# Shift of the first norm as two extra columns and a bias, six in-tiles ahead of the shift units, and r spread by one product per norm

## The edit

The first norm's shift is no longer added to `h`. It is kept as two more columns of `h` (`XC:XC + 2`, one for each stream), so a product of in-weights with these columns gives what the shift adds to every column of the output. For in-tiles 6 to 29 the two columns ride in the same matmuls, and ScalarE (or VectorE) takes them from the result as a bias. In-tiles 0 to 5 are computed without them, ahead of the shift units; once the shift is there, 96 matmuls of two columns (6 tiles x 8 x high and low) give their biases, `in_bias`. Their weight slots are held until then. The order of units becomes scale 0-3, in 0-1, scale 4-7, in 2-3, shift 0-3, in 4-5, shift 4-7, in 6 and on, and keys and values take the places of in-tiles 4 and 5, queries those of 6 to 9. The number of units multiplied whole falls from six to two, and other units get their low part on VectorE. ScalarE's reads of in-tiles that have two streams are split, as each stream has its own bias.

In every norm the diagonal of r is one operation instead of two, and r is spread by one product of up to 400 columns instead of four. At the end the products with r go to PSUM instead of back to SBUF, in three pairs of tiles on VectorE; GpSimd takes two tiles instead of one.

```diff
--- before.py
+++ after.py
@@ -75,7 +75,8 @@
 
 
 def unit_stream():
-    order = [("ada", part, k) for part in (1, 0) for k in range(KD)] + MAIN[:OUTER]
+    scale, shift = ([("ada", part, k) for k in range(KD)] for part in (1, 0))
+    order = scale[:GROUP] + MAIN[0:2] + scale[GROUP:] + MAIN[2:4] + shift[:GROUP] + MAIN[4:OUTER] + shift[GROUP:]
     first, late = OUTER, 0
...
@@ -94,18 +95,24 @@
 PAIRS = UNITS // 2
 
 
-WHOLE = [UNIT[name] for name in (("ada", 1, 0), ("ada", 1, 4), ("ada", 0, 0), ("ada", 0, 2), ("ada", 0, 4), ("ada", 0, 6))]
+WHOLE = [UNIT[name] for name in (("ada", 1, 0), ("ada", 1, 4))]
...
     held, slot, before = [None] * SLOTS, {}, {}
     for u in SPLIT:
-        s = min(range(SLOTS), key=lambda n: -1 if held[n] is None else held[n])
+        s = min(range(SLOTS), key=lambda n: -1 if held[n] is None else freed(held[n]))
         slot[u], before[u], held[s] = s, held[s], u
...
         if part < 2:
-            return (part, k) not in ((1, 6), (0, 3))
+            return (part, k) in ((1, 1), (1, 2), (1, 3), (1, 7), (0, 2), (0, 3), (0, 5), (0, 6), (0, 7))
         return k % (2 if part == 5 else 4) == 1
     if kind == "in":
-        return n[0] in (0, 3, 5)
+        return n[0] == 5
...
+K_TILE, V_TILE, Q_TILE, GATE_TILE = 4, 5, 6, 14
 MIX = TILE["mix_att", 0]
 BY_VECTOR = [kind in ("mix_att", "mix_conv", "gate", "up") or (kind == "in" and n in [v for _, v in GLU_TILES])
...
 ROOT = {"pre": 4, "var": 3, "post": 1, "ffn": 1, "end": 3}
@@ -160,7 +167,7 @@
 SWISH, PRODUCT = (3, 4, 3, 4), 1
 SCORE_BANK, AV_BANK, PT_BANK = 4, 6, 7
 CONV_BANK = (3, 5)
-FIRST_RING = (5, 4, 0, 1, 2, 6)
+FIRST_RING = (0, 5, 1, 4, 2, 6, 7)
 IN_RING = (0, 1, 2)
...
-    for first, ring in ((MIX + KD, RING), (MIX, MIX_RING), (OUTER, IN_RING), (0, FIRST_RING)):
+    for first, ring in ((MIX + KD, RING), (MIX, MIX_RING), (OUTER + 1, IN_RING), (0, FIRST_RING)):
         if t >= first:
             return ring[(t - first) % len(ring)]
...
-            return slice(G0 if any(t in pair for pair in GLU_TILES) else M0, XC)
+                return slice(0, end)
+            return slice(G0 if any(t in pair for pair in GLU_TILES) else M0, end)
 
         def unit_ahead(t):
 
-            return UNIT[TILES[t]] + min(LEAD, FIRST_LEAD + t)
+            return UNIT[TILES[t]] + min(LEAD, FIRST_LEAD + t) if t >= OUTER else UNIT[TILES[OUTER]] + FIRST_LEAD + t
 
         def ada_columns(part, k0, k1):
             if 2 <= part < 5:
                 return ada_late[:, part - 2, k0:k1, :].rearrange("p k n -> p (k n)")
             if part == 5:
...
 
         def quarters(kind):
             _, n, width = NORMS[kind]
-            return [min(c * width, n - width) for c in range(4)], n, width
-
-
-        Y_VECTOR, Y_POOL = ((0, 2), (2, 4), (4, 6), (6, 7)), (7,)
+            return [c * width for c in range(4)], n, width
+
+
+        Y_VECTOR, Y_POOL = ((0, 2), (2, 4), (4, 6)), (6, 7)
+        Y_BANKS = (5, 0, 5)
...
@@ -601,6 +623,10 @@
             def ada_product(u):
 
                 _, part, k = STREAM[u]
+                group = (1 - part) * (KD // GROUP) + k // GROUP if part < 2 else 0
+                if group > 0 and k % GROUP == 0:
+
+                    pe.wait_ge(mod_ready, group)
...
@@ -636,21 +662,15 @@
 
             def spread(kind):
 
-                at, n, width = quarters(kind)
-                for c in range(4):
-                    if c % 2 == 0:
-
-                        pe.wait_ge(diag_ready, 2 * NORMS[kind][0] + 1 + c // 2)
-                    ins = pe.matmul(psum[:, ROWS[kind], at[c]:at[c] + width], ones[0:width, :],
-                                    diag[0:width, c, 0:width], start=True, stop=True)
-                ins.then_inc(rstd_ready, 1)
+                _, _, width = NORMS[kind]
+                pe.wait_ge(diag_ready, NORMS[kind][0] + 1)
+                pe.matmul(psum[:, ROWS[kind], 0:4 * width], ones[0:width, :], diag[0:width, 0:4 * width], start=True,
+                          stop=True).then_inc(rstd_ready, 1)
                 if kind == "end":
 
                     pe.wait_ge(mod_ready, MODS_EARLY + 3)
-                    for c in range(4):
-                        ins = pe.matmul(psum[:, ADA_LATE, at[c]:at[c] + width], ones[0:width, :],
-                                        diag[0:width, c, 0:width], start=True, stop=True)
-                    ins.then_inc(row_mm, 1)
+                    pe.matmul(psum[:, ADA_LATE, 0:4 * width], ones[0:width, :], diag[0:width, 0:4 * width], start=True,
+                              stop=True).then_inc(row_mm, 1)
 
 
             onehot, rel = const("onehot"), const("rel")
...
@@ -662,17 +682,20 @@
                                         onehot[:, 127 - wd:127 - wd + CHUNK], rel, start=True, stop=True)
                 ins.then_inc(bias_mm, 1)
 
-            def first_tiles(tiles, k0, k1):
-
-                for t in tiles:
-                    u = UNIT[TILES[t]]
-                    if k0 == 0:
-                        wait_low(pe, u)
-                    cols = in_columns(t)
-                    ins = split_product(tile_out(t, cols.stop - cols.start), u, range(k0, k1), h, k0, cols,
-                                        k0 == 0, k1 == KD)
-                    if k1 == KD:
-                        ins.then_inc(mm, 1)
+            def first_features(t, k0, k1):
+
+                u, cols = UNIT[TILES[t]], in_columns(t)
+                if k0 == 0:
+                    wait_low(pe, u)
+                for k in range(k0, k1):
+                    pe.wait_ge(h_ready, k + 1)
+                    ins = split_product(tile_out(t, cols.stop - cols.start), u, [k], h, k, cols, k == 0, k == KD - 1)
+                if k1 == KD:
+                    ins.then_inc(mm, 1)
+
+            def ada_products(part, k0, k1):
+                for k in range(k0, k1):
+                    ada_product(UNIT["ada", part, k])
 
             pe.wait_ge(consts_in, 16)
...
@@ -682,19 +705,36 @@
 
 
 
-            for k in range(KD):
-                if k == 1:
-                    spread("pre")
-                ada_product(UNIT["ada", 1, k])
-            for k in range(KD):
-                if k % 2 == 0 and k > 0:
-
-                    pe.wait_ge(mod_ready, k // 2)
-                ada_product(UNIT["ada", 0, k])
-            for k in range(KD):
-
-                pe.wait_ge(h_ready, k + 1)
-                first_tiles(range(1), k, k + 1)
+            ada_product(UNIT["ada", 1, 0])
+            spread("pre")
+            ada_products(1, 1, GROUP + 1)
+            for t in (0, 1):
+                first_features(t, 0, GROUP)
+            ada_products(1, GROUP + 1, KD)
+            first_features(2, 0, GROUP)
+            for k in (4, 5):
+                for t in (0, 1):
+                    first_features(t, k, k + 1)
+            first_features(3, 0, GROUP)
+            for k in (6, 7):
+                for t in (0, 1):
+                    first_features(t, k, k + 1)
+            for t in (2, 3):
+                first_features(t, GROUP, KD)
+            ada_products(0, 0, GROUP)
+            first_features(4, 0, KD)
+            ada_products(0, GROUP, GROUP + 2)
+            first_features(5, 0, KD)
+            ada_products(0, GROUP + 2, KD)
+
+            pe.wait_ge(shift_ready, 2)
+            for t in range(OUTER):
+                u, at = UNIT[TILES[t]], IN_BIAS_COL + 4 * t
+                for k in range(KD):
+                    for a in (w_hi, w_lo):
+                        ins = pe.matmul(psum[:, IN_BIAS, at:at + 4], a[:, SLOT[u], k, :], h[:, :, k, XC:XC + 2],
+                                        start=k == 0 and a is w_hi, stop=k == KD - 1 and a is w_lo)
+            ins.then_inc(in_bias_mm, 1)
 
...
@@ -768,16 +808,13 @@
                 whole_tile(t, u, h, in_columns(t)).then_inc(mm, 1)
                 late_products(u)
 
-            for t in range(1, MIX):
+            for t in range(OUTER, MIX):
                 if t == ITEM_TILE:
 
-                    pe.wait_ge(read_act, reads(V_TILE))
+                    pe.wait_ge(read_act, reads(Q_TILE + 3))
                     for v in range(OUTER):
                         pe.wait_ge(read_dve if BY_VECTOR[v] else read_act, reads(v))
                     item_scores(0, 0)
-                if t == 4:
-
-                    pe.wait_ge(bias_read, 1)
                 in_tile(t)
...
@@ -938,47 +975,70 @@
             root("pre")
 
 
-            for g in range(EARLY):
-                high_parts(UNIT["ada", 0, 2 * g + 3] if g < EARLY - 1 else UNIT["in", 0])
-                act.wait_ge(hx_ready, g + 1)
-                act.activation(h[:, 0, 2 * g:2 * g + 2, S0:XC], hx[:, 2 * g:2 * g + 2, S0:XC], ACT.Copy)\
-                   .then_inc(h_hi, 1)
-                for k in (2 * g, 2 * g + 1):
-                    act.activation(h[:, 0, k, 0:S0], hx[:, k, 0:S0], ACT.Identity, bias=mod[:, 0, k, 0:1])\
-                       .then_inc(h_hi, 1)
+            def scaled_high(k0, k1):
+                for k in range(k0, k1):
```

(159 more changed lines are left out.)

55 lines of the change are left out of this document (34 added, 21 removed).

## The program it belongs to

```python
def modulate(x, shift, scale):
    return x * (1 + scale[:, None, :]) + shift[:, None, :]
...
def encoder_layer(x, c, ...):
    mod = jax.nn.silu(c) @ w_ada + b_ada                      # 6 * 1024 values per stream
    sh1, sc1, gt1, sh2, sc2, gt2 = jnp.split(mod, 6, axis=-1)
    h = modulate(rms_norm(x, g_pre_mix), sh1, sc1)
    q, k, v, glu_a, glu_b, gate_att, gate_conv = jnp.split(h @ w_in, IN_SPLITS, axis=-1)
    att, new_k, new_v = window_attention(...)                 # window 128, grouped queries, sinks, T5 bias
    y_att = att @ w_o_attn
    glu = glu_a * jax.nn.sigmoid(glu_b)
    dw, new_conv = causal_dwconv(glu, conv_hist, conv_w, conv_b)   # 31 taps, 512 channels
    y_conv = jax.nn.silu(layer_norm(dw, ln_g, ln_b)) @ w_pw
    merged = jax.nn.sigmoid(gate_att) * y_att + jax.nn.sigmoid(gate_conv) * y_conv
    x = x + gt1[:, None, :] * rms_norm(merged @ w_out, g_post_mix)
    h2 = modulate(rms_norm(x, g_pre_ffn), sh2, sc2)
    g_conv, new_ffn = causal_dwconv(h2 @ w_gate, ffn_hist, ffn_conv_w, ffn_conv_b)   # 3 taps, 2816 channels
    f = (jax.nn.gelu(g_conv, approximate=True) * (h2 @ w_up)) @ w_down
    x = x + gt2[:, None, :] * rms_norm(f, g_post_ffn)
    return x, new_k, new_v, new_conv, new_ffn
```

## Where the time went without the edit

| | before |
|---|---|
| time, median of 2 runs | 453.93 us (452.19 to 455.67) |
| the profiled execution | 454.14 us; span of its slowest core 452.3 us (all cores 440.6 to 452.3) |
| busy share of the span: PE, PEld, DVE, ACT, POOL | 90%, 74%, 71%, 58%, 54% |
| one high part on ScalarE (128 x 1024) | 1055 ns, x148 |
| one low part on GpSimd, on VectorE | 2294 ns, x106; 1536 ns, x48 |
| HBM read | 86.14 MB, 194 GB/s over the span |
| chain that ended last | PE 53%, DVE 23%, ACT 10%, DMA 9%, issue 4% |

### Its profile

The page is one execution under the profiler, slowest core; times in us unless marked ns, Lnnn a source line. Parts: engine busy times, 40 slices in busy tenths (PEclk is TensorE's granted clock), DMA queues, the critical chain, the costliest instruction groups (busy, mean ns, idle before and its releaser), DMA issues.

```text
span 452.3 us, 9535 instructions; the slowest of 8 cores (440.6 to 452.3 us)
## 1 busy us (share of the span) xinstructions
PE 408.1 (90%) x3773; PEld 336.1 (74%) x3773; DVE 322.0 (71%) x732; ACT 263.0 (58%) x555; POOL 243.9 (54%) x117
## 2 busy tenths in 40 slices
PE   4789999995999997996978989999999999999893
PEld 4789677674778885884867768688888888887773
DVE  2776869588798997779677778677777788232405
ACT  2545878582657755962674566777777666733110
POOL 1021599995465996495483076766666543322001
PEclk9999999997899999996995999999999999999995
DMA  7989698686254688555758007655556555145002
GB/s 222 321 256 314 251 308 283 239 269 246 94 187 143 232 278 276 191 201 201 253 163 305 1 12 286 262 188 185 187 187 193 191 204 199 55 188 132 1 1 99
DMA packets 15197, 88.23 MB, mean 195 GB/s; under 512 B 3216, under 2 KB 4496, under 8 KB 4912
## 3 DMA queue, kind: packets, MB, share of 16 engines
q1 hardware_dynamic: 15008, 87.47, 56.9%
q10 hardware_dynamic: 144, 0.14, 0.1%
HBM read 86.14 MB, written 1.54 MB: 194 GB/s over the span
## 4 chain that ended last, share of the span: by engine, by line
PE 53%; DVE 23%; ACT 10%; DMA 9%; issue 4%; SPq 0%; DVEq 0%; ACTq 0%
PE banks L587 46%; DMA raw<-in_w 6%; ACT w_hi L906 6%; DVE w_lo L1152 4%; DVE banks L1360 4%; DMA xres<-in_x 2%; PE banks L717 2%; DVE banks L1408 1%; DVE banks L1620 1%; PE banks L644 1%; PE banks L633 1%; PE banks L617 1%; ACT h_words L1086 1%; DVE banks L1641 1%; PE banks L607 1%
## 5 line engine op out<-in xcount | busy, mean ns | idle before, releaser
L569 POOL TENSOR_TENSOR w_lo<-raw,w_hi 128x1024 bf16<-128x1024 f32 x106 | 240.7, 2294 | 171.5 <-ACT w_hi L906 171.4
L587 PE MATMUL banks<-h_words,w_hi 128*128 128x276 f16 (+3 forms) x1184 | 222.1, 290 | 5.3 <-DVE w_lo L1152 3.1
L906 ACT ACTIVATE w_hi<-raw 128x1024 f16<-128x1024 f32 x148 | 151.8, 1055 | 43.4 <-DMA raw<-in_w 43.4
L587 PE MATMUL banks<-h_words,w_lo 128*128 128x276 f16 (+3 forms) x592 | 171.0, 289 | 0.0
L587 PEld LDWEIGHTS banks<-h_words,w_hi 128*128 128x128 f16 x1184 | 116.3, 100 | 37.5 <-issue 4.8
L1152 DVE TENSOR_TENSOR w_lo<-raw,w_hi 128x1024 bf16<-128x1024 f32 x48 | 73.3, 1536 | 7.7 <-ACT w_hi L906 7.5
L587 PEld LDWEIGHTS banks<-h_words,w_lo 128*128 128x128 bf16 x592 | 58.9, 99 | 15.1
L587 PE MATMUL banks<-shared,w_hi 128*128 128x272 f16 x352 | 61.3, 279 | 2.1 <-DVE w_lo L1152 2.1
L1360 DVE SCALAR_TENSOR_TENSOR banks<-glu,cst,banks 128x304 f32<-128x304 f32 x116 | 53.3, 529 | 0.0
L587 PE MATMUL banks<-shared,w_lo 128*128 128x272 f16 x176 | 49.1, 279 | 0.0
L587 PEld LDWEIGHTS banks<-shared,w_hi 128*128 128x128 f16 x352 | 34.3, 98 | 8.8 <-DVE w_lo L1152 2.4
(11 more groups left out here) (182 smaller groups left out, 505.9 us busy)
## 6 DMA issues: line engine op xcount, KB each, us to landing
raw<-in_w SPq DMA_DIRECT2D x80, 1024.0 KB, 6.0
xres<-in_x SPq DMA_DIRECT2D x2, 800.0 KB, 9.4
out_y<-xres SPq DMA_DIRECT2D x3, 272.0 KB, 2.2
cst<-in_consts SPq DMA_DIRECT2D x1, 485.0 KB, 5.0
out_y<-xres ACTq DMA_DIRECT2D x1, 136.0 KB, 2.0
out_y<-xres SPq DMA_DIRECT2D x1, 136.0 KB, 2.2
bias_s<-merged_words SPq DMA_DIRECT2D x8, 5.0 KB, 6.3
out_kp<-kk SPq DMA_DIRECT2D x1, 64.0 KB, 5.4
```

The costliest lines, as they stand in the source:

```text
L569: nc.gpsimd.tensor_tensor(w_lo[:, SLOT[u]], raw_unit(u), w_hi[:, SLOT[u]], ALU.subtract)\
L587: ins = pe.matmul(out, a[:, SLOT[u], wk, :], moving[:, xpart, k0 + n, cols], start=start and n == part == 0, stop=stop and n == len(tiles) ...
L906: act.activation(w_hi[:, SLOT[u]], raw_unit(u), ACT.Copy).then_inc(hi_done, 1)
```

## A guess before measuring

Where the change acts, the prediction took weight arrival, then TensorE, as the bound. Of 13 us head start it took 3 off, leaving 10, plus 1 at the end: 454 - 10 - 1 = 443 us, range 436 to 452.

## Timing with the edit

The edit cost 0.78% of the run time.

| | before | after |
|---|---|---|
| time, median | 455.38 us (15 runs) | 458.75 us (16 runs) |
| ratio of after to before | | 1.0078, 95% interval 1.0054 to 1.0103 |
| spans of the eight cores in the profiled execution | 440.6 to 452.3 us | 445.1 to 455.5 us |
| their middle value | 446.0 us | 452.1 us |
| mean granted clock of TensorE, by core | 0.954 to 0.972 | 0.943 to 0.953 |

The change made the kernel 0.8% slower: inside the 2% band, but clear of the measurement, and on the other side of what was forecast (443 us). The time is that of the slowest core. Ratios leave out executions in which one die ran at a lower clock, so one of them rests on two runs only.

A forecast was written before the change was run, and what follows sets the result against it.

The forecast's parts named there:

- Tile 6 starts at about 56 us: In-tiles: tile 6's weights land about 52.8 us, then high part 1.06 us and GpSimd low part 2.2 us.
- The tenth tile ends at about 70 us, 13 us ahead: TensorE's first ten in-tiles: six done early, four query tiles left at 3.3 us each; about 70 instead of 82.7 us.
- I take 3 us off: Up to 171 us, the common bias wait, GpSimd's units and ScalarE's extra pieces take 3 us; 10 us gained.
- About 1 us at the end: Kernel end: one wide product spreading r, and three products into PSUM instead of four into SBUF, give about 1 us.
- The way to a slower time: In-tiles: GpSimd limits head start to 4 us, ScalarE adds 12, bias 3: 465 us; over 2% slower, chance 0.05.
- The first and the last term: In-tiles: GpSimd's pace holds the head start to 4 us; bias products and their reads add 3 us.
- The 12 us: Later in-tiles: 0.5 us of extra ScalarE work for each of 24 falls on the chain, 12 us.

The follow-up runs named there:

- the second half of the change alone: Kernel before with only one diagonal and one product spreading r per norm, last products with r in PSUM in three pairs, two tiles on GpSimd: ratio 0.9999.

## Looking back

### Why the prediction was wrong

The forecast was 443 us (range 436 to 452): TensorE 13 us ahead after ten in-tiles, 3 us of it lost, 1 us gained at the end. Measured were 458.75 us for 455.38 before, a ratio of 1.0078 (1.0054 to 1.0103).

**The main cause.** TensorE's work was moved forward, and what TensorE needs from ScalarE was moved back, behind one late bias. TensorE ended the tenth in-tile 6.8 us sooner and then stood 10.5 us for ScalarE's read of the last query tile. ScalarE had stood from 54.98 to 61.97 us; the wait that ended last was the one for the bias of the first six tiles. For 2.7 of these 7.0 us its next weights had not arrived either (they landed at 57.7 us), and 4.3 us were the bias alone. By the Trainium skill, "TensorE: Matmul & The Clock Gate", section "Architectural detail: the array is 16× 32×32, not 1× 128×128", the queues of ScalarE and VectorE are strictly first in, first out. The trace agrees: ScalarE's high part at 61.97 us needs nothing of the bias and still stood behind the wait for it. GpSimd, which lives on ScalarE's high parts and had no pause before the change (34.5 of 34.5 us busy from 52 to 86.5 us), worked 4.21 of the 10 us from 52 us on. The low part of in-tile 6 came 4.0 us sooner than before (56.1 for 60.1 us), that of in-tile 10 then 2.4 us later (76.1 for 73.7 us).

With the bias of those tiles set to zero and the wait gone, the loss of the middle core (the middle value of the eight cores' spans) fell from about 6 us to 2.9 us and the ratio from 1.0078 to 1.0021 (0.9986 to 1.0056); the same with the first reads and taps moved forward gave 3.5 us and 1.0024 (0.9978 to 1.0069). So the wait for the bias is about half of the loss, shown by taking it away. ScalarE went on 3.0 us sooner then (58.94 us), and the low part of in-tile 10 came at 72.8 us, 3.3 us sooner. GpSimd still worked only 6.14 of those 10 us, as weights arrived late: its pause there is mostly not the bias.

**"Tile 6 starts at about 56 us."** This added up arrival, high part and low part of the tile's weights. That sum was right: the low part was ready at 56.1 us. But TensorE began the tile at 61.33 us. The chain put the shift products among in-tiles 4 and 5, of 4.09 us each, so that the last shift product ended at 57.1 us. The forecast had nothing for that. 1.5 us of small VectorE steps followed, and the 96 bias products took 2.72 us by themselves. Earlier on the same chain, two low parts on VectorE took 5.38 us together while GpSimd ran beside it; alone they take 1.2 us each. By the Trainium skill, "SBUF — State Buffer", section "Who interferes with whom", a VectorE instruction with two inputs from SBUF contends with a GpSimd instruction that reads SBUF, over ports that only one of them can hold at a time; these rows agree with it.

**"The tenth tile ends at about 70 us, 13 us ahead."** It ended at 75.9 us, 6.8 us ahead. The size was half, the direction right; the missing 6 us are the late start of tile 6.

**"I take 3 us off."** Here the prediction failed. The 3 us stood for everything that could hold the head start up, the common wait of the first six reads for the bias among it, and no sum of rows gave their size. All of the head start went, and more. TensorE stood 10.5 us for ScalarE's read of the last query tile, because ScalarE had eight tiles to read (four of the first six and the four query tiles), a table to load (1.28 us) and 14 high parts to make in the 24.5 us behind the bias, with no moment free. The first attention scores began at 86.2 us for 83.2 on the middle core. The forecast had looked at busy shares of the whole stage (GpSimd 100.8 of 123.5 us). They hid that GpSimd had no pause where the change acts, and ScalarE's order of work wasn't looked at.

**What wasn't in the sum at all: the clock.** Before, TensorE had no long pause from 47.5 to 83 us, and its clock was granted in full. After, behind its waits, it had the lower of its two levels (1.2 GHz instead of 2.4) for 17.1 us between 50 and 100 us. On the slowest core the in-tile behind the first scores took 5.81 us at a granted clock of 0.55, for 3.21 us at 1.00; as a middle value it took 4.8 us for 3.3. By the Trainium skill, "Advanced Engine Details and Errata", section "Clock Domains", the array's clock is gated to 1.2 GHz when idle, and the rows agree. Scores 3.0 us late became a first attention item 4.6 us late (93.4 for 88.8 us), and 1.5 of the 1.6 us more are this in-tile. From there on the pace is nearly that of before (37.0 us for four items, 36.5 before); at the last tap it was 6.0 us, at the end 6.1 on the middle core.

**VectorE's late start.** Its taps (the operations of the 31-tap convolution) began at 70.4 us for 62.6, since the first products of the convolution need the bias too. In the kernel before, 8 us of operations put ahead of the taps cost 7.8 us of the middle core's span: VectorE's queue has no room there, and its low parts and ScalarE's reads came later with it. In the changed kernel, with the wait for the bias gone and the taps begun at 59.8 us, the last tap came 3.5 us sooner, 2.0 us of which the zero bias gave by itself, and the span gained nothing over the zero bias. With twelve taps left out the last tap came 7.1 us sooner and the span no sooner. So late taps don't carry the 3 us that remain. Whether they have a share in the half that goes with the bias, the runs don't tell, as late taps and late high parts both begin with the bias.

**"About 1 us at the end."** This was for one wide product to spread r, and for the last products in three pairs. Right. From the last down product to the end it took 11.9 us for 12.9; with this half of the change alone, the middle core was 0.9 us faster, and the ratio 0.9999 (0.9957 to 1.0041) doesn't show it.

**The way to a slower time** that the prediction named was GpSimd's pace (a head start of 4 us only), 0.5 us more of ScalarE in each of 24 later in-tiles, 12 us in all, and 3 us for the bias and its reads: 465 us. The first and the last term point the right way: the low part of in-tile 6 came 4.0 us sooner, and taking the wait for the bias away gave back about 3 us. The 12 us were wrong: with ScalarE's extra pieces of reading taken out, the last tap came 1.3 us sooner, and the span no sooner.

**What stays open.** With the wait for the bias gone, 3 us or so are still lost, though the low parts come ahead of before and the first scores as before. TensorE still stood 3.4 to 7.6 us ahead of the scores and had the lower clock for 13.7 us between 50 and 100 us; the in-tile behind the scores took 5.5 us for 3.3 (granted clock 0.50 in it on one core read), and the first attention item was 2.1 us late. The rest of the loss thus shows first at this in-tile; that the clock is its cause is read from the trace and not shown by a run that keeps the clock up. A shorter lookahead of ScalarE with the zero bias brought the scores 5 us ahead of before and lost it again by the fifth item (ratio 1.0112), as low parts came later (94.7 us for 91.4 at unit 38). No run shows what would have turned the early TensorE work into time. In the down projection, far behind, TensorE stands for a late transfer and its low part, 2.1 to 6.6 us on the four cores read after, 1.8 to 4.5 us on the three read before, and the middle value of its length is 67.9 us for 64.2. It is 66.4 us with the second half of the change alone, and single cores of the kernel before lie between 63.3 and 69.0 us. Whether the change has a part in it wasn't tested.

### What to carry to other kernels

Work moved forward on the engine that looks like the bound is worth only what the engines that feed it are ahead: look at each of them in the very window where the change acts, as one that is busy 24.5 of 24.5 us there can be hidden in an average of 82%. A common late wait (one bias for six tiles) put into an in-order queue stops all that the queue would do for others; here it kept ScalarE from weights that had landed 4.3 us before, and cost about 3 us of the span. A wait in a trace isn't all owed to what ended it: ask what else was missing meanwhile, and take it away to see. A head start of TensorE that ends in a wait can also cost clock behind it (5.81 us for 3.21 for the same in-tile here).

### What the runs showed of the hardware

- One tiny operation of VectorE can take microseconds. In the profiled execution of the kernel before it did on core 3:

```profile
102.00 0.18 DVE att L1422
102.20 0.17 DVE att L1423
102.37 6.23 DVE banks L1408
108.62 0.20 DVE banks L1409
```

The operation at L1408 adds 128 x 4 numbers and takes 0.17 us as a rule. On the seven other cores the same one took 0.2 to 3.1 us; after the change none took over 2.2 us in the profiled execution. What held it up isn't shown. It may be why the slowest core (here this one) lost 3.2 us while the middle one lost 6.1.
- Between calls the kernel before differed by 2 us on the middle core (447.2 and 444.8 us), with its clock at 0.963 to 0.965. A difference of that size between calls says nothing of a change.
